# The input stage of a convolution, attention and SwiGLU layer: second column tile asked for behind the first, squares a tile sooner, units tile by tile

### What does this kernel compute?

```
u = einsum("bsd,dc->bsc", rmsnorm(x, mix_pre_g), w_mix_in)   # D = 1024 -> 2560 columns
b_a, c_a, v_a, glu_v, glu_g = split(u)                       # 512 columns each
y_a = b_a * causal_dwconv(c_a * v_a, conv_a_w)               # 3 taps
z   = causal_dwconv(glu_v * sigmoid(glu_g), conv_b_w) + conv_b_b   # 31 taps
y_b = silu(layernorm(z))
x = x + rmsnorm(concat([y_a, y_b]) @ w_mix_out)
x = x + rmsnorm(cross_attention(rmsnorm(x), rmsnorm(mem)))   # 256 memory tokens
x = x + rmsnorm(swiglu(rmsnorm(x)))                          # hidden 2816
```

### What was edited?

SyncE asks for tile 1 directly behind tile 0 instead of when the second weight quarter has landed; tile 2 still waits for that quarter. The units run tile by tile: the four of tile 0, the four of tile 1, and so on. The squares, their sums and the spread product of a tile stand earlier in the programs of ScalarE, VectorE and TensorE. The waits, the buffers and the arithmetic stay.

```diff
@@ -219,11 +219,10 @@
             return {n: i + 1 for i, n in enumerate(names)}
 
 
-        CVO = [(0, 0), (0, 1), (0, 2), (1, 0), (1, 1), (1, 2), (0, 3), (1, 3)]
-        CVO += [(q, c) for q in range(2, NQ) for c in range(4)]
+        CVO = [(q, c) for q in range(NQ) for c in range(4)]
         CI = order(CVO)
 
-        RAFTER = {(0, 2): 1, (0, 3): 2, (2, 1): 3, (3, 1): 4, (4, 1): 5}
+        RAFTER = {(0, 1): 1, (1, 1): 2, (2, 0): 3, (3, 0): 4, (4, 0): 5}
 
         GS = [("g", 0), ("g", 1), ("g", 2), ("hz",), ("g", 3), ("g", 4), ("kv", 0), ("g", 5), ("g", 6), ("b", 0),
               ("g", 7), ("g", 8), ("hzp",), ("g", 9), ("g", 10), ("g", 11), ("b", 1), ("g", 12), ("g", 13),
@@ -878,31 +877,39 @@
 
             square(0)
             rstd_cols(0)
+            square(1, (0, 1, 2))
             cv_ev(0, 0)
+            square(1, (3, 4))
             cv_ev(0, 1)
-            square(1)
             rstd_cols(1)
             cv_ev(0, 2)
+            cv_ev(0, 3)
+            square(2)
             cv_ev(1, 0)
-            square(2, (0, 1))
             cv_ev(1, 1)
-            square(2, (2,))
+            rstd_cols(2)
+            square(3, (0, 1))
             cv_ev(1, 2)
-            square(2, (3, 4))
-            cv_ev(0, 3)
-            rstd_cols(2)
+            square(3, (2, 3))
             cv_ev(1, 3)
-            square(3)
-            for t in range(2, NQ):
-                cv_ev(t, 0)
-                cv_ev(t, 1)
-                rstd_cols(t + 1)
-                cv_ev(t, 2)
-                if t + 2 <= NQ:
-                    square(t + 2, (0, 1))
-                cv_ev(t, 3)
-                if t + 2 <= NQ:
-                    square(t + 2, (2, 3))
+            cv_ev(2, 0)
+            rstd_cols(3)
+            square(4, (0, 1))
+            cv_ev(2, 1)
+            square(4, (2, 3))
+            cv_ev(2, 2)
+            cv_ev(2, 3)
+            cv_ev(3, 0)
+            rstd_cols(4)
+            square(5, (0, 1))
+            cv_ev(3, 1)
+            square(5, (2, 3))
+            cv_ev(3, 2)
+            cv_ev(3, 3)
+            cv_ev(4, 0)
+            rstd_cols(5)
+            for c in (1, 2, 3):
+                cv_ev(4, c)
             q.wait_ge(l_sm, 16)
             tap(0)
             for n in GS:
@@ -1143,33 +1150,37 @@
             e.memset(epsc[:, 1:2], RMS_EPS).then_inc(d_c, 1)
             for k in range(1, 6):
                 add_squares(0, k)
-            h_cols(0, 0, 8)
+            h_cols(0, 0, 4)
+            add_squares(1, 1)
+            h_cols(0, 4, 6)
+            add_squares(1, 2)
+            add_squares(1, 3)
+            h_cols(0, 6, 8)
+            add_squares(1, 4)
             cv_mul(0, 0)
+            add_squares(1, 5)
             cv_mul(0, 1)
             q.wait_ge(l_id, 16)
             e.tensor_copy(out=ident[:], in_=idf[:]).then_inc(d_c, 1)
-            for k in range(1, 6):
-                add_squares(1, k)
-            h_cols(1, 0, 8)
+            h_cols(1, 0, 4)
             cv_mul(0, 2)
-            cv_mul(1, 0)
+            h_cols(1, 4, 8)
+            cv_mul(0, 3)
             add_squares(2, 1)
-            cv_mul(1, 1)
             add_squares(2, 2)
             add_squares(2, 3)
-            cv_mul(1, 2)
+            cv_mul(1, 0)
             add_squares(2, 4)
             add_squares(2, 5)
-            cv_mul(0, 3)
-            h_cols(2, 0, 8)
-            cv_mul(1, 3)
-            for t in range(2, NQ):
-                cv_mul(t, 0)
-                cv_mul(t, 1)
+            cv_mul(1, 1)
+            for t in range(1, NQ):
                 h_cols(t + 1, 0, 4)
-                cv_mul(t, 2)
+                cv_mul(*((t, 2) if t == 1 else (t, 1)))
                 h_cols(t + 1, 4, 8)
-                cv_mul(t, 3)
+                for c in (3,) if t == 1 else (2, 3):
+                    cv_mul(t, c)
+                if t + 1 < NQ:
+                    cv_mul(t + 1, 0)
 
             q.wait_ge(d_h, 8 * NQ)
             e.tensor_copy(out=hh[:, :, :, :], in_=hT[:, :, :].rearrange("p k (s t) -> p k t s", t=TW)[:, :, 0:HT, :]).then_inc(d_c, 1)
@@ -1431,8 +1442,8 @@
             columns(0)
             e.dma_start(out=sm[:], in_=small_d).then_inc(l_sm, 16)
             e.dma_start(out=idf[:], in_=id_d).then_inc(l_id, 16)
+            columns(1)
             q.wait_ge(l_wc[1], 16)
-            columns(1)
             columns(2)
             for t in range(3, NQ + 1):
                 q.wait_ge(d_h, 8 * (t - 2))
```

### Where does the old version spend its time?

One profiled execution on the slowest core, in us unless ns is written; L12 is line 12 of the kernel. 1 busy time (PEld: TensorE's weight loads), 2 busy tenths in 40 slices (PEclk: granted clock), 3 DMA queues, 4 the chain that ended last, 5 costly groups with the idle time before them and its releaser, 6 DMA issues.

```text
span 903.6 us, 12724 instructions; the slowest of 8 cores (896.5 to 903.6 us)
## 1 busy us (share of the span) xinstructions
PE 850.9 (94%) x4508; PEld 413.4 (46%) x4508; DVE 412.1 (46%) x537; ACT 285.8 (32%) x524; POOL 122.2 (14%) x237
## 2 busy tenths in 40 slices
PE   3698999998779999999999999999999999999997
PEld 1344454476434444444444444444444444444443
DVE  3467555848556877777522322233221322221113
ACT  2344311232556665555612201122011220111111
POOL 0045100001122432233110000000000000000000
PEclk9799999999999999999999999999999999999999
DMA  8939622009955445564999212122222122210011
GB/s 149 267 110 156 109 42 56 12 1 156 189 133 168 127 124 155 140 140 87 183 200 207 82 60 102 61 41 65 58 87 77 48 59 59 78 63 1 1 48 70
DMA packets 38286, 89.72 MB, mean 99 GB/s; under 512 B 17456, under 2 KB 19408, under 8 KB 37456
## 3 DMA queue, kind: packets, MB, share of 16 engines
q0 software_dynamic: 6912, 33.82, 23.3%
q1 hardware_dynamic: 31312, 55.09, 18.9%
HBM read 102.75 MB, written 16.81 MB: 132 GB/s over the span
## 4 chain that ended last, share of the span: by engine, by line
PE 80%; DMA 5%; DVE 4%; issue 4%; ACT 4%; POOL 3%; DVEq 0%; SPq 0%; POOLq 0%; ACTq 0%
PE pp L437 79%; DMA wqT<-w_qT 2%; DMA xTs<-xT 1%; DVE hT L975 1%; PE pp L444 1%; DMA winc<-w_inc 1%; POOL st L1296 1%; ACT junk L824 1%; ACT pb L867 1%; DVE mx L1257 1%; POOL acc L1308 0%; ACT h2T L849 0%; DVE tm L978 0%; DVE acc L978 0%; DVE xr L975 0%
## 5 line engine op out<-in xcount | busy, mean ns | idle before, releaser
L437 PE MATMUL pp<-h3a,wgu 128*128 128x512 bf16 x704 | 152.9, 379 | 0.0
L437 PE MATMUL pp<-wd,actb 128*128 128x512 bf16 x704 | 152.6, 379 | 0.0
L437 PE MATMUL pp<-h3b,wgu 128*128 128x512 bf16 x704 | 152.3, 379 | 0.0
L978 DVE TENSOR_TENSOR actb<-pp,sg 128x512 bf16<-128x512 f32 x88 | 60.8, 691 | 196.4 <-PE pp L437 196.0
L877 ACT ACTIVATE sg<-pp 128x512 f32<-128x512 f32 x88 | 52.5, 597 | 218.4 <-PE pp L437 216.7
L978 DVE TENSOR_TENSOR tm<-pp,G 128x1024 f32<-128x1024 f32 (+1 forms) x49 | 58.9, 1202 | 134.3 <-ACT sgb L824 114.4
L437 PEld LDWEIGHTS pp<-wd,actb 128*128 128x128 bf16 x704 | 69.0, 98 | 83.0
L437 PEld LDWEIGHTS pp<-h3b,wgu 128*128 128x128 bf16 x704 | 68.8, 98 | 83.1
L437 PEld LDWEIGHTS pp<-h3a,wgu 128*128 128x128 bf16 x704 | 68.7, 98 | 82.4
L1291 POOL TENSOR_SCALAR st<-st 128x1 f32<-128x1 f32 x79 | 19.0, 240 | 547.2 <-ACT sgb L824 228.9
L437 PE MATMUL pp<-hT,winc 128*128 128x416 bf16 x320 | 66.5, 370 | 9.1 <-DVE hT L975 8.8
(11 more groups left out here) (121 smaller groups left out, 814.2 us busy)
## 6 DMA issues: line engine op xcount, KB each, us to landing
xr<-x SPq DMA_DIRECT2D x36, 512.0 KB, 5.7
wgu<-w_gu POOLq DMA_DIRECT2D x22, 512.0 KB, 5.5
out<-xr SPq DMA_DIRECT2D x15, 512.0 KB, 2.9
xTs<-xT SPq DMA_DIRECT2D x17, 416.0 KB, 7.7
wd<-w_dn POOLq DMA_DIRECT2D x11, 512.0 KB, 19.0
xs<-x SPq DMA_DIRECT2D x8, 512.0 KB, 7.0
x<-xr SPq DMA_DIRECT2D x8, 512.0 KB, 2.6
x<-xs SPq DMA_DIRECT2D x8, 512.0 KB, 5.9
```

Of the source, the lines that this page charges most:

```text
L437: return e.matmul(out, lhsT=lhsT, rhs=rhs, start=k == 0, stop=k == n - 1)
L978: return e.tensor_tensor(out=out, in0=in0, in1=in1, op=op)
```

### How fast was the old version?

| | before |
|---|---|
| median of 3 runs | 905.46 us (904.44 to 907.68) |
| the profiled execution, its time | 905.15 us |
| the profiled execution, span of its slowest core | 903.6 us |
| TensorE matmul busy, share of the span | 850.9 us, 94% |
| VectorE busy | 412.1 us, 46% |
| ScalarE busy | 285.8 us, 32% |
| GpSimd busy | 122.2 us, 14% |
| granted TensorE clock, by core | 0.985 to 0.992 |

### What did the forecast say?

Input stage bound early by DMA, later by the squares-to-hT chain. From the fourth quarter (37 to 40 us), 48, 3.5, 2.5 and 2.5 us give 93.5 to 96.5; 5 us saved gives 900.5 us (896.5 to 904.5).

### What happened to the run time?

Slower: a run takes 1.4% more time than it did.

The changed kernel takes 918.80 us (median of 4 runs, 917.52 to 920.21) against 905.69 us of the kernel before in the same runs: a ratio of 1.0141, 95% interval 1.0126 to 1.0156. It is 13 us slower.

What follows compares the result with a forecast made beforehand.

Steps and rivals of the forecast that it cites:

- leftover waits for hT and for GpSimd's sums about 2.5: Input stage, after the fourth weight quarter lands: TensorE's remaining waits for normalised columns and GpSimd's sums, about 2.5 us together.
- The clock: Input stage, after the fourth weight quarter lands: TensorE's low clock adds 2.5 us to the stage.
- The strongest way to slower: Tiles take most DMA time, fourth quarter lands at about 46 us, TensorE idles longer; about 908 us; slower had 0.06.
- the likely case: Input stage loads: with half the DMA time for each queue, the fourth weight quarter lands at 37 to 40 us.
- The gain forecast for the stage: Input stage ends at about 93.5 to 96.5 us instead of 99.5 us, a gain of 3 to 6 us.
- Its source: Input stage: tile 1 leaves the DMA path behind the second weight quarter, where its load ended TensorE's wait at 28.7 us.
- That TensorE hardly waits behind the stage: After the input stage TensorE hardly waits, so the stage's 3 to 6 us reach the end; 5 us taken.

### Why was the prediction wrong?

It forecast 900.5 us (896.5 to 904.5) and put 0.06 on slower; 918.8 us were measured.

The main cause of the loss is the order of two loads: GpSimd's for the weights of the GLU units, which come behind the input stage, and SyncE's for the memory tile (the memory tokens, sixth and last of the column tiles). The change lets the request for the GLU weights overtake that for the memory tile (53.40 and 54.54 us, where it was 64.55 and 59.59 us). The memory tile then loads slowly beside the GLU weights, and what is left of it more slowly still beside the key and B weights that follow them; its last piece takes 40.4 us to land, where no piece took over 5.4 us on that core before. TensorE waits 19.8 us for the memory tile's sum of squares on the slowest core, once, in the middle of the last tile's units. With only the GLU weights' request moved behind the sums of tile 4, the changed kernel took 898.4 us; with only the memory tile's request moved back by 10 us, the kernel before took 928.9 us.

Point by point:

- *The step that failed* was a term of the sum for the end of the stage, "leftover waits for hT and for GpSimd's sums about 2.5" (`hT` are the normalised columns). The waits for `hT` were small, 4.2 us in all on the slowest core, but that for GpSimd's sum was 19.8 us. The prediction gave no working for this term and followed the loads only up to tile 3 and the fourth weight quarter. It never asked which loads GpSimd itself requests behind those sums, and what they now run into. In GpSimd's program the request for 2 MB of weights stands right behind the sum of tile 3, so an 11 us earlier sum is an 11 us earlier request.
- *The clock* adds a little: TensorE's granted clock was 0.50 of full, the lower level of 1.2 GHz, from 84 us, while it stood still, until 104 us, and 1.00, or 2.4 GHz, from 105 us. The 48 matmuls of the last three units took 9.6 us; at the 68 in 12 us that the kernel before shows at full clock they would take 8.5 us. So the clock cost about 1 us, and the wait 19.8 us, of the 21.8 us by which core 7's last unit matmul starts later than with the GLU weights' request moved (111.4 and 89.6 us).
- *The strongest way to slower*, as the prediction saw it, was that the fourth and last quarter of the stage's weights would land at 46 us, which gave 908 us. It did not happen: the quarter was in at about 30 us, where 37 to 40 us had been the likely case, and TensorE had no gap from 20 to 40 us. Slower came from a load that the prediction did not name.
- *The gain forecast for the stage*, 3 to 6 us, was there, and under-sized. With the GLU weights' request moved, the last unit matmul on the slowest core starts at 89.7 us, against 99.3 us before and a forecast end of 93.5 to 96.5 us, which was counted from a fourth quarter 7 to 10 us later than it came. The kernel then takes 0.9907 of the time before (0.9881 to 0.9932), 8.4 us less by that ratio, where 5 had been taken.
- *Its source* was named in part only. Asking for tile 1 early, alone, changed nothing (ratio 1.0000, 0.9981 to 1.0019): the first weight quarter came later, the first unit started at 19.6 us instead of 17.2 us, and that took back what the earlier tile gave. The gain came only with the new order of units, squares and sums; how it divides between these, and whether it needs the early tile 1, was not measured.
- *That TensorE hardly waits behind the stage*, so that what the stage gains reaches the end, held nearly: with the GLU weights' request moved, core 7's units ended 9.7 us earlier than before (its first GLU matmul at 89.8 us, not 99.5 us), and its span was 7.6 us shorter; where the other 2 us went is open.

Why the memory tile gets so little: on core 7 of the changed kernel the profile counts, by queue (packets, MB, share of 16 engines), first from 62 to 66 us, beside the GLU weights, then from 82 to 86 us, with the key and B weights under way:

```profile
q0 software_dynamic: 150, 0.55, 82.8%
q1 hardware_dynamic: 151, 0.15, 13.6%
```

```profile
q0 software_dynamic: 37, 0.61, 90.0%
q1 hardware_dynamic: 30, 0.03, 2.6%
```

The weights come through GpSimd's queue (q0), with a cast, in packets that hold an engine for 0.35 us each in the first stretch (0.828 x 4 us x 16 / 150) and 1.56 us in the second (0.900 x 4 us x 16 / 37); the memory tile comes through SyncE's (q1) in packets of 0.06 us (0.136 x 4 us x 16 / 151). The counts of the two queues are about one for one in both stretches, so the memory tile moved 0.15 MB in 4 us beside the GLU weights and 0.03 MB later. It did not stand still until the weights were done; it came a small packet at a time. The Trainium skill, page "DMA: Bandwidth & Descriptors", section "Queues, rings and completion order", states that an engine goes round its queues a packet at a time. The trace agrees by these counts, 150 to 151 and 37 to 30. That the length of the packets is the reason was argued from two stretches of one run; no run here changed the length alone.

### What carries over to other kernels?

Loads asked for from two engines' programs can have an order that no semaphore holds, as here; work that moves an engine forward moves its requests too. Before speeding up a stage, list the requests each engine makes behind the work you bring forward, and check whether one of them now gets ahead of a load that is needed sooner; if so, put the bulk load behind it, in the program or by a wait. Here that turned 918.8 us into 898.4 us. When cores with the same program end 25 us apart, and not the same cores late each time, look for such a race.

### What did the runs show of the hardware that was not expected?

A load of 1 MB whose pieces landed in 3.2 to 7.5 us on the eight cores when it was asked for some 5 us ahead of the GLU weights took up to 19.0 us behind those weights (2 MB as written, cast on the way), when the loads behind those were held back, and up to 40.4 us when the convolution, key and B weights (3.75 MB as written) followed. The DMA share was 0.94 from 54 to 80 us and the rate 164 GB/s, so nothing looked idle: the wrong bytes were moving. And eight cores with one program split into 890 to 891 us and 908 to 917 us in one execution.
